# Out-projection of a hybrid decoder layer: two token tiles in seven quarter products in place of eight, with the operand sums on GpSimd

## The edit

```diff
+    w_out = w[:, :].rearrange("p (k n) -> p k n", k=KD)
+    M["w_quarter"] = [[w_out[:, 4 * i:4 * i + 4, j * BANK:(j + 1) * BANK] for j in range(2)] for i in range(2)]
+    M["w_sum"] = [M["ring_d"][:, i * 2048:(i + 1) * 2048].rearrange("p (k n) -> p k n", k=4) for i in (1, 0, 2)]
...
+        pool.wait_ge(M["w_out_scaled"], KD)
+        (b11, b12), (b21, b22) = M["w_quarter"]
+        t1, t2, t4 = M["w_sum"]
+        o = Order(pool, M["w_out_sums"])
+        o.done(nc.gpsimd.tensor_tensor(t1, b12, b11, ALU.subtract))
+        o.done(nc.gpsimd.tensor_tensor(t2, b22, t1, ALU.subtract))
+        o.mark(nc.gpsimd.tensor_tensor(b12, b22, b12, ALU.subtract))
+        o.mark(nc.gpsimd.tensor_tensor(t4, b21, t2, ALU.subtract))
...
+def load_down(sp, M, A, e, r):
+    ws = bass.ds((e % 4) * 4 + e // 4, 1)
+    dn = M["ring_d"][:, r * D_COLS:(r + 1) * D_COLS].rearrange("p (f n) -> p f n", f=D_EXP // P)
     sp.dma_start(dn, A["w_down"][0, ws].rearrange("e (f p) n -> p (e f) n", p=P)).then_inc(M["s_expert"][r], 16)
...
-    catT = [u[:, a:a + 1024].rearrange("p (k t) -> p k t", k=KD) for a in (3072, 1024)]
+    o_att, o_ssm = M["o_att"], M["qn"]
+    att_rows = o_att[:, :, :].rearrange("p c n -> p (c n)")
+    catT = [v.rearrange("p (k t) -> p k t", k=KD)
+            for v in (u[:, 3072:4096], u[:, 1024:2048], M["conv"][:, 6, 0:D], M["conv"][:, 7, 0:D],
+                      u[:, 3072:4096], u[:, 1024:2048], att_rows[:, 0:D], att_rows[:, D:2 * D])]
...
+    (B11, B12), (B21, B22) = M["w_quarter"]
+    T1, T2, T4 = M["w_sum"]
+    T3 = B12
+    PAIRS_T, N_PROD = NT // 2, 7
+    sum_banks = lambda p: [(2, 1, 3), (1, 3, 2), (3, 2, 1)][p % 3]
+    def quarters(p):
+        e, f = catT[2 * p], catT[2 * p + 1]
+        return e[:, 0:4, :], e[:, 4:8, :], f[:, 0:4, :], f[:, 4:8, :]
+    def cat_sums(p):
+        _, a12, a21, _ = quarters(p)
+        rows = [o_att[:, 2 * p + i, :].rearrange("p (k t) -> p k t", k=4) for i in range(2)]
+        return rows[0], rows[1], a21, a12
+    ENDS = {(0, 0): 2, (1, 1): 5, (0, 1): 6, (1, 0): 7}
+    h_done = lambda c, half: N_PROD * (c // 2) + ENDS[c % 2, half]
+    row_done = lambda c: N_PROD * (c // 2) + N_PROD - 1 + c % 2
...
+                    for e in range(2):
+                        sp.wait_ge(o_full, N_PROD * (PAIRS_T - 1) + 3 + e)
+                        load_down(sp, M, A, e, e)
+            sp.wait_ge(o_full, N_PROD * PAIRS_T)
+            load_down(sp, M, A, 2, 2)
...
+            o = Order(pool, summed)
+            for p in range(PAIRS_T):
+                a11, a12, a21, a22 = quarters(p)
+                s1, s2, s3, s4 = cat_sums(p)
+                if p == 0:
+                    pool.wait_ge(first_copied, 1)
+                pool.wait_ge(att_transposed, 2 * p + 1)
+                pool.wait_ge(cat_transposed, 2 * p + 1)
+                o.done(nc.gpsimd.tensor_tensor(s1, a21, a22, ALU.add))
+                o.mark(nc.gpsimd.tensor_tensor(s2, s1, a11, ALU.subtract))
+                o.done(nc.gpsimd.tensor_tensor(s3, a11, a21, ALU.subtract))
+                pool.wait_ge(o_full, N_PROD * p + 2)
+                o.mark(nc.gpsimd.tensor_tensor(s4, a12, s2, ALU.subtract))
...
-            def out_products(c, half, k0, k1):
+            def product(p, n, k0=0, k1=4):
+                a, b, c = sum_banks(p)
+                a11, a12, _, a22 = quarters(p)
+                s1, s2, s3, s4 = cat_sums(p)
+                bank, left, right, starts = [(a, a11, B11, True), (b, a12, B21, True), (a, s2, T2, False), (c, s1, T1, True),
+                                             (a, s3, T3, False), (c, s4, B22, False), (a, a22, T4, False)][n]
+                if k0 == 0:
+                    read = [None, 6, 1, 7, 3, 4, 5][n]
+                    if n in (1, 3):
+                        if p >= 1:
+                            pe.wait_ge(h_added, N_PROD * (p - 1) + read)
+                    elif n >= 2:
+                        pe.wait_ge(h_added, N_PROD * p + read)
+                    if n >= 2:
+                        pe.wait_ge(summed, 4 * p + [2, 1, 3, 4, 1][n - 2])
+                        if p == 0:
+                            pe.wait_ge(M["w_out_sums"], [2, 1, 3, 1, 4][n - 2])
                 for k in range(k0, k1):
-                    last = nc.tensor.matmul(ps[:, 2 + half, :], catT[c % 2][:, k, :],
-                                            w_out[:, k, half * BANK:(half + 1) * BANK], start=(k == 0), stop=(k == KD - 1))
-                if k1 == KD:
+                    last = nc.tensor.matmul(ps[:, bank, :], left[:, k, :], right[:, k, :], start=(k == 0 and starts),
+                                            stop=(k == 3), skip_group_check=True)
+                if k1 == 4:
                     last.then_inc(o_full, 1)
...
+                product(0, 0)
+                attention_transposes(1)
+                product(0, 1)
+            def first_products(p):
+                e, f = 2 * p - 2, 2 * p - 1
+                pe.wait_ge(att_transposed, 2 * p + 1)
+                pe.wait_ge(cat_transposed, 2 * p)
+                product(p, 0, 0, 2)
+                route(e)
+                product(p, 0, 2, 4)
+                h_transposes(f, 1)
+                h_transposes(f, 0)
+                product(p, 1, 0, 2)
+                route(f)
+                product(p, 1, 2, 4)
...
             SS.tensor(pe, first_tile)
-            for c in range(NT):
-                if c >= 1:
-                    first_half(c)
-                    pe.wait_ge(h_ready, 2 * c)
-                out_products(c, 1, 0, 4)
-                if c >= 1:
-                    route(c - 1)
-                if c == NT - 1:
+            for p in range(PAIRS_T):
+                e, f = 2 * p, 2 * p + 1
+                more = p + 1 < PAIRS_T
+                if p >= 1:
+                    first_products(p)
+                product(p, 2)
+                if more:
+                    attention_transposes(e + 2)
+                if p == 0:
+                    pe.wait_ge(R.y_read, NT)
+                h_transposes(e, 0)
+                product(p, 3)
+                if not more:
                     count_early()
-                out_products(c, 1, 4, 6)
-                if c == 0:
-                    pe.wait_ge(R.y_read, NT)
-                h_transposes(c, 0)
-                out_products(c, 1, 6, KD)
+                product(p, 4)
+                if more:
+                    attention_transposes(f + 2)
+                product(p, 5)
+                product(p, 6, 0, 2)
+                h_transposes(e, 1)
+                if more:
+                    product(p, 6, 2, 4)
+            product(PAIRS_T - 1, 6, 2, 3)
+            route(NT - 2)
+            h_transposes(NT - 1, 1)
+            product(PAIRS_T - 1, 6, 3, 4)
+            route(NT - 1, (1,))
+            h_transposes(NT - 1, 0)
             route(NT - 1, (0,))
-            h_transposes(NT - 1, 1)
-            route(NT - 1, (1,))
             count_rest()
...
-            def cat_transpose(c):
+            def cat_transpose(c, half):
                 dve.wait_ge(cat_ready, 3 * (c + 1))
-                transpose_chunks(nc, catT[c % 2][:, 4:8, :], o_ssm[:, c, :].rearrange("p (k n) -> p k n", k=4))\
-                    .then_inc(cat_transposed, 1)
-            def residual(c, half):
-                dve.wait_ge(s_x[c % 2], 16 * (c // 2 + 1))
-                dve.wait_ge(o_full, 2 * c + half + 1)
-                n = slice(half * BANK, (half + 1) * BANK)
-                tt(h[:, c, n], ps[:, 2 + half, :], x_in[c % 2][:, n], ALU.add).then_inc(h_ready, 1)
+                src, dst = o_ssm[:, c, :].rearrange("p (k n) -> p k n", k=4), catT[c][:, 4:8, :]
+                for i in (2 * half, 2 * half + 1):
+                    for j in range(P // 32):
+                        last = nc.vector.transpose(dst[j * 32:(j + 1) * 32, :, i * 32:(i + 1) * 32],
+                                                   src[i * 32:(i + 1) * 32, :, j * 32:(j + 1) * 32])
+                if half == 1:
+                    last.then_inc(cat_transposed, 1)
+            def addition(p, n):
+                a, b, s = sum_banks(p)
+                c, half, bank, adds = [(0, 0, a, False), (0, 0, b, True), (0, 1, a, False), (1, 1, s, False), (1, 1, a, True),
+                                       (0, 1, s, True), (1, 0, a, False)][n]
+                c += 2 * p
+                cols = slice(half * BANK, (half + 1) * BANK)
+                if n in (0, 3):
+                    dve.wait_ge(s_x[c % 2], 16 * (p + 1))
+                if adds:
+                    dve.wait_ge(h_added, N_PROD * p + {1: 1, 4: 4, 5: 3}[n])
+                dve.wait_ge(o_full, N_PROD * p + n + 1)
+                tt(h[:, c, cols], ps[:, bank, :], h[:, c, cols] if adds else x_in[c % 2][:, cols], ALU.add)\
+                    .then_inc(h_added, 1)
...
+            SS.vector(dve, next_cat)
+            for p in range(PAIRS_T):
+                e, f = 2 * p, 2 * p + 1
+                more = p + 1 < PAIRS_T
```

(178 more changed lines are left out.)

## What the kernel has to compute

```python
def reference(x, ..., w_out, ffn_norm_w, router_g_w, ..., w_gate, w_up, w_down):
    # x: (1, 1024, 1024) float32
    h = x
    for l in range(DEPTH):                       # DEPTH = 1
        u = rms_norm(h, attn_norm_w[l])
        proj = u @ w_in[l]
        ...
        o_att = rms_norm(o_att, attn_out_norm_w[l])                  # (1, 1024, 512)
        o_ssm = mamba2_mixer(...)                                    # (1, 1024, 512)
        h = h + jnp.concatenate([o_att, o_ssm], axis=-1) @ w_out[l]  # w_out: (1024, 1024)
        h = h + hier_moe(rms_norm(h, ffn_norm_w[l]), ...)            # 16 experts, two for each token
    return h
```

## The kernel as it stood

| what | value |
|---|---|
| median of 3 runs | 1191.0 us (1188.29 to 1193.54) |
| profiled execution, its own time | 1193.55 us |
| its span in the profile | 1191.8 us |
| PE (TensorE matmul) busy | 1120.5 us, 94% |
| DVE (VectorE) busy | 675.9 us, 57% |
| ACT (ScalarE) busy | 306.0 us, 26% |
| POOL (GpSimd) busy | 119.7 us, 10% |
| mean granted clock of TensorE | 0.977 |

### Profiler output for the unedited kernel

How to read it: one execution, slowest core, us unless ns; L and a number is a source line. 1 busy time by engine, 2 the same in 40 slices (tenths; PEclk the granted TensorE clock), 3 DMA queues, 4 the chain that set the end, 5 groups by cost and what they waited for, 6 DMA issues and landing times. The chain is left out here.

```text
span 1191.8 us, 14782 instructions
## 1 busy us (share of the span) xinstructions
PE 1120.5 (94%) x4905; PEld 673.8 (57%) x4906; DVE 675.9 (57%) x1531; ACT 306.0 (26%) x734; POOL 119.7 (10%) x173
## 2 busy tenths in 40 slices
PE   6999999999999999999999988999984999999995
PEld 3544664444566777777777778555552444444442
DVE  2422223332344666677666459644459887887883
ACT  2311121111233434343333356322211000000000
POOL 0000000000000000000000043000002233333332
PEclk9999999999999999999999989999996999999998
DMA  6210330200000000000000070332244988899432
GB/s 239 68 40 0 115 114 1 70 1 17 1 2 3 4 2 4 2 2 2 2 1 1 1 283 1 98 145 106 106 154 149 329 271 294 313 380 353 165 102 80
DMA packets 72066, 119.79 MB, mean 101 GB/s; under 512 B 14305, under 2 KB 49217, under 8 KB 72009
## 3 DMA queue, kind: packets, MB, share of 16 engines
q1 hardware_dynamic: 60920, 88.08, 21.5%
q0 software_dynamic: 11088, 30.95, 7.4%
HBM read 105.90 MB, written 21.50 MB: 107 GB/s over the span
## 5 line engine op out<-in xcount | busy, mean ns | idle before, releaser
L1441 DVE STREAM_TRANSPOSE big_w<-big_w 32x256 f32<-32x256 f32 x400 | 174.3, 436 | 32.1 <-DMA big_w<-hn_dram,misc 25.6
L1609 PE MATMUL ps<-ring_gate_up,big_w 128*128 (+1 forms) x400 | 182.0, 598 | 2.0 <-DVE big_w L1441 2.0
L462 PE MATMUL ps<-big_w,big_u 128*128 128x512 f32 (+1 forms) x448 | 174.4, 544 | 0.0
L1043 ACT ACTIVATE big_u<-ps,big_w 128x384 f32<-128x384 f32 (+15 forms) x192 | 90.0, 522 | 187.6 <-DVE big_w L1104 169.4
L983 PE MATMUL ps<-ring_down,big_u 128*128 128x65 f32 x912 | 115.7, 276 | 16.7 <-DVE big_u L1119 8.6
L983 PEld LDWEIGHTS ps<-ring_down,big_u 128*128 128x128 f32 x912 | 109.5, 192 | 36.4 <-ACT big_u L1052 14.7
L462 PEld LDWEIGHTS ps<-big_w,big_u 128*128 128x128 f32 x448 | 83.9, 192 | 75.9 <-issue 69.9
L1609 PEld LDWEIGHTS ps<-ring_gate_up,big_w 128*128 128x128 f32 x400 | 74.8, 192 | 87.6 <-issue 87.6
L952 PE MATMUL ps<-ring_down,misc 97*128 97x512 f32 (+3 forms) x320 | 122.9, 494 | 1.3 <-ACT ring_gate_up L1062 1.3
L1865 PE MATMUL ps<-big_w,big_u 128*128 128x512 f32 x256 | 114.7, 595 | 0.9 <-ACT big_u L2007 0.9
L1104 DVE TENSOR_REDUCE big_w<-ps 128x2 f32<-128x768 f32 (+15 forms) x96 | 78.2, 815 | 62.1 <-PE ps L957 53.3
(11 more groups left out here) (323 smaller groups left out, 1161.1 us busy)
## 6 DMA issues: line engine op xcount, KB each, us to landing
ring_gate_up<-in_w_gate SPq DMA_DIRECT2D x16, 1024.0 KB
ring_gate_up<-in_w_up SPq DMA_DIRECT2D x16, 1024.0 KB
ring_down<-in_w_down SPq DMA_DIRECT2D x16, 1024.0 KB
big_w<-in_w_in SPq DMA_DIRECT2D x10, 1024.0 KB, 7.2
misc<-in_x SPq DMA_DIRECT2D x16, 512.0 KB, 3.4
big_w<-in_w_out SPq DMA_DIRECT2D x8, 512.0 KB, 6.4
hn_dram<-big_u SPq DMA_DIRECT2D x8, 512.0 KB, 2.7
out<-ring_gate_up SPq DMA_DIRECT2D x8, 512.0 KB, 3.6
```

What stands on the lines that cost most here:

```text
L462: last = nc.tensor.matmul(ps[:, b, 0:width], uT[:, k, c * P:(c + 1) * P], wbuf[:, n % 2, k, 0:width], start=(k == 0), stop=(k == KD - 1))
L1043: last = nc.scalar.activation(weights(j)[:, i * n:(i + 1) * n], src, ACT.Exp, bias=neg[:, br, h:h + 1])
L1441: last = nc.vector.transpose(dst[j * 32:(j + 1) * 32, :, i * 32:(i + 1) * 32], src[i * 32:(i + 1) * 32, :, j * 32:(j + 1) * 32])
L1609: last = nc.tensor.matmul(ps[:, 2 + b, :], xT[:, b, k, :], ring_gu[:, bass.ds(at + k * 2 * D_EXP, BANK)], start=(k == 0), stop=(k == KD - 1))
```

## Forecast, written ahead of the run

TensorE was taken as the bound in the out-projection, VectorE as setting the pace of the state-space chunks. The sum was 1191.0 - 13.7 + 3.7 + 4.0 + 0.5 = 1185.5 us, range 1180 to 1191.

## On the chip

Change in run time: +0.51%.

The changed kernel takes 1197.26 us (median of 11 runs, 1194.19 to 1201.64) where the kernel before takes 1191.0 us: a ratio of 1.0051, 95% interval 1.0033 to 1.0069. It is slower, although TensorE has less to do. The head of the page after (busy us, share of the span, instructions) shows both sides: PE fell from 1120.5 to 1110.4 us, while DVE rose from 675.9 to 697.5 and POOL from 119.7 to 158.5.

A forecast was written before the change was run, and what follows sets the result against it.

The forecast's parts named there:

- an outcome that had been given a chance of 0.07: Whole kernel: slower than the kernel before by over 0.5%, chance 0.07; faster by over 0.5% had 0.45, within 0.5% 0.48.
- the price of GpSimd's weight sums: State-space stage: GpSimd's four weight sums slow VectorE in three more chunks at 1.3 us each, adding 4 us.
- GpSimd's own time: State-space stage: GpSimd's four weight sums take an estimated 23 us, until about 749 us.
- the clock behind TensorE's wait for the first addition: Out-projection: the prediction gave no term to a slower TensorE clock after the wait.
- The wait itself: Out-projection: TensorE stands still once for about 3.7 us, until VectorE makes the first addition behind the last chunk.
- Sixteen products of 0.86 us: Out-projection: four pairs of tiles lose 16 products of 0.86 us each from TensorE's path, saving 13.7 us.
- The order at the end of the last pair: End of the last pair: routing choices now stand between additions, which may cost 0.5 us.
- The forecast's own way to a slower kernel: GpSimd's two-input sums take twice the scaling's time per element, slow six chunks, delay first input sums: 8 us more, 1193.5 us.

## Review

### Why the prediction was wrong

The forecast was 1185.5 us, 5.5 us less than the kernel before; measured were 1197.26 us, 6.3 us more, an outcome that had been given a chance of 0.07. The main cause is that GpSimd's four weight sums hold up VectorE in the state-space stage, where VectorE sets the pace. They lengthen that stage from 57.6 to 70.8 us, 13.2 us; added alone to the kernel before, they cost 12.5 us of its time (1204.35 against 1191.89 us). That eats nearly all of the 13.7 us that the removed products save, and a standstill of TensorE with a slow clock behind it, 7.3 us, makes the kernel slower.

Step by step:

- The step that failed is the price of GpSimd's weight sums: they were to slow VectorE in three chunks of the state-space stage ("That is three chunks more at 1.3 us, or 4 us"), and they cost 13.2 us. The price of a chunk was read beside another operation, a scaling with one tensor input and 1,024 elements a pass, and carried over by the number of elements. (By that number, too, it was short: the four sums write as many elements as the eight scaling passes, but read twice as many.) What counts is how long one pass holds an operation that reads two tensors from SBUF: beside the sums these took up to 4.87 us in place of 0.69, to just after a pass's end. All four such operations of one chunk met a pass each, and that chunk took 20.4 us in place of 7.3. GpSimd's own time was forecast too long (23 us; 19.2 us measured), so the stage suffered more from fewer microseconds of GpSimd.
- A second term was put at nothing: the clock behind TensorE's wait for the first addition. The next four products took 6.38 us at a mean granted clock of 0.55, 2.94 us more than at full clock. With the first two additions moved earlier the four products took 3.66 us, and the out-projection was 4.0 us shorter; a wait for ScalarE took over part of the gap.
- The wait itself, once, was forecast at 3.7 us (the rows that it was read from give 3.6): right in place and nearly in size, 4.35 us. One of VectorE's operations ahead of the addition was held as well, by the first pair's input sums (1.23 us in place of 0.69).
- Sixteen products of 0.86 us leave the path, 13.7 us: right. With the wait and the slow clock behind it, this gives the out-projection's 132.49 us (138.90 before) within 0.04 us.
- The order at the end of the last pair, forecast at 0.5 us, cost nothing that shows: the out-projection's sum closes without it, and the rest behind took 299.66 us against 299.79.
- The forecast's own way to a slower kernel, sums that take twice the scaling's time per element and slow six chunks for 8 us more, named the right engine with the price of a chunk unchanged. The sums were quicker for each element that they write (19.2 us in all, 22.8 for the scaling), and the chunks that met them were not more but far dearer.

Two runs say what the price depends on. With each sum in four pieces of 512 elements, the same volume, the stage fell from 70.75 to 64.27 us and the kernel to 1190.91 us. With passes of 2,048 elements and one tensor input instead, alone on the kernel before, the stage took 66.69 us: the length of the pass counts, and the loss was larger with the second input. With the sums moved behind the seventh of the eight chunks, two of them among the first pair's input sums, the stage took 57.67 us, but the passes held the router's preparations, and the kernel still took 1190.90 us.

The Trainium skill states in "SBUF — State Buffer", section "Who interferes with whom", that a VectorE instruction with two SBUF inputs contends with a GpSimd instruction that reads SBUF. The trace agrees: in the state-space stage only the operations with both tensors in SBUF were held (4.48 us in place of 0.68 beside the first sum), and those with one input in PSUM kept 0.68 us. The section "SBUF: two separate sides" of that page of the Trainium skill has whoever starts first hold the ports that the two engines share for the whole instruction, while the other waits. For the two-input sums the trace agrees (four ends 0.54 to 0.55 us behind a pass's end). For the one-input passes it does not, and the measurement decides: the first VectorE operation beside them ended at 724.34 us, and the pass that started at 720.1 us took 5.44 us, to 725.5.

Left open: pieces and early additions together were not tried, nor sums made on another engine. Whether the seven products can end faster than the eight is therefore not shown; the two best runs here are level with the kernel before (ratios of 0.9992 and 0.9990, both intervals around 1). Why a one-input pass lets VectorE in earlier stays open too: the two kinds of pass differ in their operation and length as well as in their inputs.

### What to carry to other kernels

An idle GpSimd is not free beside a VectorE that sets the pace: before giving it work, list the VectorE operations that run at that time and read both tensors from SBUF, and price each at the rest of a whole GpSimd pass, not at a share of GpSimd's busy time (beside passes with one tensor input the price here was lower). If the work must lie there, cut it into short passes (512 elements in place of 2,048 halved the loss here). And when a product is made to go on in a bank that another engine must read first, look for what that engine still does ahead of the read, and add what the clock loses behind the gap.

### What the runs showed of the hardware that was not expected

- A GpSimd pass with one tensor input lets VectorE in before its end. The passes of 2,048 elements took 5.44 us; VectorE's first held operation beside them ended 1.2 us before its pass (724.34 against 725.5), where beside the two-input passes it ended 0.54 us after.
- On GpSimd the multiplication by a column (5.44 us for 2,048 elements) was slower than the subtraction of two tensors (4.51 us). Both were measured beside VectorE's chunks, so part of either may be waiting.
- Operations of VectorE with one SBUF input can be held too. With the sums moved behind the stage a cast of 128 x 128 took 1.29 us in place of 0.22, and a scalar operation on 128 x 4 elements took 4.34 us in place of 0.10, while the 32 by 32 transposes beside a GpSimd pass kept their 5.04 us for sixteen.
- A standstill of TensorE of 4.35 us was followed by a granted clock of 0.55 over 6.38 us, and one of 4.91 us in another run by 0.55 over 6.30 us; behind one of 2.54 us it stayed at 1.00.
